# Latent attention of a hybrid encoder: the exponent of a unit in two ScalarE instructions of 512 keys instead of one of 1024

**Profiler page.** The page is one execution under the profiler, slowest core; times in us unless marked ns, Lnnn a source line. Parts: engine busy times, 40 slices in busy tenths (PEclk is TensorE's granted clock), DMA queues, the critical chain, the costliest instruction groups (busy, mean ns, idle before and its releaser), DMA issues.

```text
span 2356.5 us, 29079 instructions
## 1 busy us (share of the span) xinstructions
PE 2235.5 (95%) x11410; PEld 1862.0 (79%) x11410; DVE 1676.9 (71%) x2119; ACT 1017.9 (43%) x1793; POOL 358.7 (15%) x232
## 2 busy tenths in 40 slices
PE   6999998989999999888999999998899999999898
PEld 5888886778888887677888888777788888877777
DVE  4399876984449986797545988679653698877953
ACT  3333334763333333576343343357533334236741
POOL 1222220000121222000111223100011222220000
PEclk8999998999999999899999999989999999999999
DMA  4211111015211111002411111100332111100012
GB/s 153 72 36 50 36 41 36 1 54 189 72 58 41 41 37 49 28 10 96 155 55 63 45 41 36 41 27 19 144 108 72 45 37 41 46 31 28 29 62 90
DMA packets 38806, 136.33 MB, mean 58 GB/s; under 512 B 4720, under 2 KB 5232, under 8 KB 38672
## 3 DMA queue, kind: packets, MB, share of 16 engines
q1 hardware_dynamic: 38672, 134.47, 16.6%
HBM read 116.63 MB, written 17.83 MB: 57 GB/s over the span
## 4 chain that ended last, share of the span: by engine, by line
PE 78%; DVE 15%; ACT 4%; issue 3%; POOL 0%; DMA 0%; SPq 0%; POOLq 0%; ACTq 0%; DVEq 0%
PE ps L523 44%; PE ps L772 14%; PE ps L721 3%; DVE PTb L1194 3%; DVE bnb L1470 3%; PE ps L736 2%; PE ps L756 2%; PE ps L576 2%; PE ps L602 2%; PE ps L590 2%; DVE accC L1276 1%; PE ps L533 1%; PE ps L280 1%; DVE woR L1194 1%; ACT PTb L1082 1%
## 5 line engine op out<-in xcount | busy, mean ns | idle before, releaser
L523 PE MATMUL ps<-hT,stat 128*128 128x512 f32 x4416 | 1059.7, 394 | 1.1 <-POOL stat L831 1.1
L523 PEld LDWEIGHTS ps<-hT,stat 128*128 128x128 f32 x4416 | 818.3, 188 | 166.0 <-POOL stat L831 2.9
L1276 DVE SCALAR_TENSOR_TENSOR accC<-uC,parT,accC 128x1024 f32<-128x1024 f32 x240 | 421.3, 1793 | 2.6
L831 POOL TENSOR_TENSOR stat<-raw,stat 128x1024 fp32r<-128x1024 f32 x92 | 249.9, 2717 | 939.6 <-ACT stat L913 939.6
L772 PE MATMUL ps<-woR,catR 128*128 128x512 f32 x1536 | 353.4, 390 | 13.3 <-DVE catR L1194 13.3
L772 PEld LDWEIGHTS ps<-woR,catR 128*128 128x128 f32 x1536 | 286.9, 188 | 72.9 <-DVE catR L1194 14.1
L736 PE MATMUL ps<-ident,Pb 128*128 128x128 f32 x1024 | 139.8, 280 | 44.9 <-ACT Pb L1074 44.4
L736 PEld LDWEIGHTS ps<-ident,Pb 128*128 128x128 f32 x1024 | 118.7, 144 | 79.6 <-ACT Pb L1074 70.1
L1074 ACT ACTIVATE Pb<-ps,bnb 128x1024 f32<-128x1024 f32 x128 | 142.9, 1116 | 87.8 <-DVE bnb L1470 87.2
L1194 DVE TENSOR_TENSOR PTb<-ps,PTb 128x512 fp32r<-128x512 f32 x256 | 164.2, 681 | 21.9 <-ACT PTb L1082 21.4
L1470 DVE TENSOR_REDUCE bnb<-ps 128x1 f32<-128x1024 f32 x128 | 156.2, 1220 | 32.2 <-PE ps L721 31.3
(11 more groups left out here) (190 smaller groups left out, 2828.1 us busy)
## 6 DMA issues: line engine op xcount, KB each, us to landing
raw<-w_in SPq DMA_DIRECT2D x100, 512.0 KB, 3.5
y<-xs SPq DMA_DIRECT2D x32, 512.0 KB, 2.6
raw<-w_out SPq DMA_DIRECT2D x24, 512.0 KB, 3.4
xs<-x SPq DMA_DIRECT2D x16, 512.0 KB, 3.5
xs<-y SPq DMA_DIRECT2D x16, 512.0 KB, 3.5
xd<-x SPq DMA_DIRECT2D x8, 512.0 KB, 10.1
ropeT<-rope SPq DMA_DIRECT2D x4, 1024.0 KB, 5.8
rawX<-w_out SPq DMA_DIRECT2D x8, 512.0 KB, 4.2
```

The source lines that it names most:

```text
L523: last = mm(ps[:, 2 * (c % 2) + h, :], w[:, a, k, :], hT[:, h, b, k, :], start=(k == 0 and (a, b) == (0, 0)), stop=(k == KD - 1 and (a, b) ...
L831: pool.tensor_tensor(dst[:, 1], src, dst[:, 0].bitcast(F32), ALU.subtract).then_inc(q["wlo"], 1)
L1276: last_tap[j] = conv.add(stt(accC[:, j, :], uC[:, j, t:t + T], w, accC[:, j, :], ALU.mult, ALU.add))
```

**Old kernel.**

| what | value |
|---|---|
| time, median of 3 runs | 2358.07 us (2357.99 to 2358.46) |
| profiled execution, its own time | 2358.34 us |
| profiled execution, span from first to last instruction | 2356.5 us |
| busy: TensorE, VectorE, ScalarE, GpSimd | 2235.5, 1676.9, 1017.9, 358.7 us |
| latent attention of the first pass | about 392 to 524 us of the span |

**Reference program.**

```python
q = (_rmsnorm(q_lat, g_q) @ w_q_up).reshape(bsz, s, MLA_HEADS, MLA_NOPE + MLA_ROPE)
kv = (_rmsnorm(kv_lat, g_kv) @ w_kv_up).reshape(bsz, s, MLA_HEADS, MLA_NOPE + MLA_V)
...
sc = (jnp.einsum('bqhd,bkhd->bhqk', qn_b, k_nope)
      + jnp.einsum('bqhr,bkr->bhqk', qr_b, k_rot)).astype(jnp.float32) * scale
p = jax.nn.softmax(sc, axis=-1).astype(v.dtype)
return jnp.einsum('bhqk,bkhd->bqhd', p, v)
```

**Patch.** The exponent of a unit is computed by two instructions of 512 keys each, each with its own row sum (bsm has two columns a unit) and its own be_ok signal, so that be_ok counts to 2 NB a pass. b_transpose waits for be_ok ahead of each half instead of ahead of both. b_scores waits for the second half of the unit two before, as it waited for that whole unit. b_recip first adds the two sums of each of its two units and waits for its own addition, then takes the reciprocal.

```diff
-        bsm = sm("bsm", NB)
+        bsm = sm("bsm", 2 * NB)
...
-                 "bs_mm": NB, "bm_ok": NB, "be_ok": NB, "br_ok": NB // 2, "bt_mm": 2 * NB, "bpt_hi": 2 * NB, "bpt_lo": 2 * NB,
+                 "bs_mm": NB, "bm_ok": NB, "be_ok": 2 * NB, "br_ok": NB // 2, "bt_mm": 2 * NB, "bpt_hi": 2 * NB, "bpt_lo": 2 * NB,
...
-                            pe.wait_ge(*got("be_ok", u - 1))
+                            pe.wait_ge(*got("be_ok", 2 * u - 2))
...
-                        pe.wait_ge(*got("be_ok", u + 1))
                         for half in range(2):
+                            pe.wait_ge(*got("be_ok", 2 * u + half + 1))
...
-                        act.activation(Pb[:, u % 2, :], pair(u), ACT.Exp, bias=bnb[:, u:u + 1], accum_out=bsm[:, u:u + 1]).then_inc(q["be_ok"], 1)
+                        for half in range(2):
+                            cols = slice(half * HALF, (half + 1) * HALF)
+                            act.activation(Pb[:, u % 2, cols], pair(u)[:, cols], ACT.Exp, bias=bnb[:, u:u + 1],
+                                           accum_out=bsm[:, 2 * u + half:2 * u + half + 1]).then_inc(q["be_ok"], 1)
...
-                        dve.wait_ge(*got("be_ok", 2 * w + 2))
-                        dve.reciprocal(brc[:, 2 * w:2 * w + 2], bsm[:, 2 * w:2 * w + 2]).then_inc(q["br_ok"], 1)
+                        dve.wait_ge(*got("be_ok", 4 * w + 4))
+                        own.add(tt(brc[:, 2 * w:2 * w + 2], bsm[:, 4 * w:4 * w + 4:2], bsm[:, 4 * w + 1:4 * w + 4:2], ALU.add))
+                        own.wait()
+                        dve.reciprocal(brc[:, 2 * w:2 * w + 2], brc[:, 2 * w:2 * w + 2]).then_inc(q["br_ok"], 1)
```

**Estimate beforehand.** It took TensorE to bound some stretches and ScalarE with VectorE the others. 12 x 0.25 + 4 x 0.18 - 0.6 = 3.1 us a pass, 12.5 in four, gave 2370.6 us, range 2361 to 2380.

**Outcome.** New time over old: 1.0047, so close to no change.

| | time, median (lowest to highest) | profiled execution: time, span |
|---|---|---|
| before | 2357.62 us (2357.09 to 2358.46, 6 runs) | 2358.34, 2356.5 us |
| after | 2368.51 us (2366.76 to 2371.32, 6 runs) | 2371.17, 2369.4 us |

The ratio is 1.0047, 95% interval 1.0034 to 1.0060: 10.9 us slower, where 12.5 were predicted. The profiled execution of after is at the long end of its runs; I come back to that under the clock, in the account of the prediction.

The account below looks back on a forecast made before the run.

Parts of the forecast that it names:

- the clock: Rival: TensorE idles more in the last third's ring and its clock falls, 14 us on top, 2385; chance 0.06.
- early half, first units: First four transposes start 0.43 us sooner, cutting TensorE's waits ahead of units 0 and 2: 0.6 us a pass gained.
- gapless stretches: Two stretches where TensorE works without a gap: the added ScalarE and VectorE costs are hidden, nothing paid.
- steps 9 and 17: Next head's keys stand between exponent and b_hi, VectorE waits for ScalarE: 2 e + 2 d a pass.
- steps 12 and 20: VectorE works without waiting, so the added addition counts: 2 d a pass.
- ring, four couples: Units 21 to 29, closed ScalarE-VectorE loop without TensorE: two exponents each, 8 e; period 8.0 to 8.2 us instead of 7.57.
- units 29 and 31: End of the stage, one exponent each before b_hi: 2 e a pass, which nothing gives back.
- e: Extra ScalarE time for one exponent in two instructions: 0.25 us, bounds 0.11 to 0.45.
- d: VectorE's added addition ahead of the reciprocal: 0.18 us a couple where VectorE is the path, at least 0.07 if hidden.
- only VectorE pays: Rival: ScalarE has slack, so only the addition counts, in nine places, 1.0 us a pass: 2362; chance 0.12.
- the early half pays throughout: Rival: TensorE's 44.4 us of waits for exponents are on the path, half or more come back: 2336; chance 0.07.

Follow-up runs that it names:

- the filler: 24 unused matmuls on TensorE between the last b_out and the output product: added to after, 2360.36 us; added to before, 2353.72 us.
- the second taking of before with the filler: Before with the same 24 unused matmuls, run again beside two other kernels: 2355.03 us, ratio 0.9981.
- the kernel with four units split: After, with only units 0 to 3 of each pass taking their exponent in two instructions, all others as in before: 2358.82 us, ratio 1.0003.
- The kernel without the early half: After, with the first half of the transposes waiting for both sums: 2381.84 us, ratio 1.0104.
- the moved b_half: b_half put ahead of the exponent at odd steps from 21 on: in after 2359.06 us, in before 2359.93 us.

**Why the prediction was right, and where its terms were not.**

Before and after can't be laid over each other as they are, since the half clock at the stage's start differs. The two kernels with the filler can: in the first pass both run that start at 1.00, and the filler comes behind the stage. (Before with the filler has a half-clock stretch from 466 to 469 us, between b_max(19) and b_max(21); it takes 9.10 us there, as before does without one.) Starts of b_max, less that of b_max(0), in us:

| | b_max(4) | 8 | 10 | 11 | 13 | 17 | 19 | 21 | 29 | 31 | catR |
|---|---|---|---|---|---|---|---|---|---|---|---|
| before, filler | 12.26 | 25.39 | 32.06 | 38.67 | 45.76 | 59.31 | 69.50 | 78.59 | 108.87 | 115.47 | 122.08 |
| after, filler | 11.42 | 24.81 | 31.58 | 38.53 | 45.80 | 59.75 | 70.18 | 79.48 | 111.13 | 117.98 | 124.82 |
| difference | -0.84 | -0.58 | -0.48 | -0.14 | 0.04 | 0.44 | 0.68 | 0.89 | 2.26 | 2.51 | 2.74 |

2.74 us a pass, where 3.1 were predicted. Four such passes make 11.0 us, but that is a sum at equal clock and not a measured time: the medians of these two kernels lie 6.6 us apart, 5.3 with the second taking of before with the filler, and the 10.9 us between before and after hold clock as well (below). Term by term:

| term, a pass | predicted | measured | from |
|---|---|---|---|
| early half, first units | -0.6 | -0.68 | unit 8 of the kernel with four units split: 24.71 - 25.39 |
| gapless stretches | 0 | 0.60 | 4 to 10 (0.36) and 13 to 17 (0.40), less 0.16 that is in the line above |
| steps 9 and 17 | 0.86 | 0.58 | 10 to 11, 17 to 19 |
| steps 12 and 20 | 0.36 | 0.39 | 11 to 13, 19 to 21 |
| ring, four couples | 2.0 | 1.37 | 21 to 29 |
| units 29 and 31 | 0.5 | 0.48 | 29 to 31, 31 to catR |
| sum | 3.1 | 2.74 | |

- **e and d** held: 0.24 and 0.18, for 0.25 and 0.18. One of the two rows behind e was misread: the 1028 ns of L919 are a tanh out of PSUM and not a copy, and e came out all the same.
- **The early half** was worth what was said at the start of the stage. It was said to work by TensorE's two waits there going; they did not go whole (unit 2's weight loads still wait 0.40 and 0.25 us in after), the transposes started sooner.
- **The ring** is the mis-sized term: 0.34 us a couple, not 0.5. The step that failed is "the early half does not help, since b_hi(23) starts when b_half's two copies are done and not when the transposes are". It starts when both are, and before they ended together. With the early half the transposes fell out of it, and b_half's gap to b_hi shrank by 0.11. The kernel without the early half has 2.26 us from exponent to b_hi, 0.25 more than before: e in full.
- **The gapless stretches** are the step that was wrong: "hidden by TensorE", argued from busy shares. For the first couple of the first stretch, 6.67 us in before and 6.66 in after by the starts of L751, it held; the next two took 6.73 and 6.78 us, against 6.66 and 6.65. In the second stretch VectorE had no slack inside the couple: its combine ended just as TensorE came to L751. There d went onto the loop whole, and leaving the addition out brought TensorE's 0.89 us back. Of the 0.60 the addition is 0.48. The Trainium skill, "Perfetto Trace Analysis", section "Identifying the Most-Contended Engine", warns that TensorE's matmul busy share doesn't say how near its limit it is, and has the share of weight loads read instead; the rows bear that out, 17.00 to 16.91 in the one and 15.25 to 14.87 in the other. The last 0.12 of the 0.60 were not traced.
- **Steps 9 and 17**: VectorE's waits for b_hi grew to only 0.51 and 0.89, from 0.38 and 0.84; 0.28 us less than predicted. The kernel without the addition tells which part: e is paid in full, 0.24 at each, and d only at step 9, 0.10 of 0.36.
- **The clock** was a rival, put in the ring. There it stayed at 1.00. It fell behind the stage instead, at the output product, and was gained at the stage's start, where unit 4 comes 1.82 us sooner after b_max(0) than before (11.92 for 13.74) and not 0.84 as at equal clock. In the profiled executions both count: stages 1.75, 1.80, 1.83 and 1.25 us longer, the rest of a pass 1.55 to 1.61 longer, 13.0 in all, against 12.9 in the spans. So only 6.6 of the 13.0 lie in the stage, where the prediction had all of its 12.5; the other 6.3 are the new half clock behind it, which the prediction did not have. At the start of the stages the clock gave 4.3 us back (10.96 less 6.63). That the total comes near the forecast is therefore partly luck: the forecast had neither the 4.3 nor the 6.3. The cost at equal clock, 2.74 us a pass for 3.1, is not luck as a whole, but two of its terms were off in opposite directions, the gapless stretches by 0.60 and the ring by 0.63. In its runs after's time goes from 2366.76 to 2371.32, the mean granted clock from 0.990 down to 0.982: the profiled execution is one of the two longest.

The rival "only VectorE pays" is out by e on the ring's path; "the early half pays throughout" needed b_hi free of b_half, which the moved b_half then gave it: 2368.5 to 2359.1.

What stays open: why half-clock stretches come at some places of a pass and not at others. With the filler, before lost the one at 394 us of the first pass, before any filler had run, and in its second profile the first two passes started the stage at full clock (unit 4 at 12.26) and the last two not (13.66, 13.70). Nothing here says how to choose the order of work so that they stay away.

**What to carry to other kernels.**

Splitting an instruction so that its consumer can start early pays only where nothing else ends at the same moment: ask of a waiting instruction what the second-latest thing is, and move both, or neither. Split only where the consumer is on the path; elsewhere the second instruction and read-out, 0.24 us here, are paid for nothing. And before costing an addition at nothing behind a busy engine, follow the other engine's loop through one period, since a full row of matmuls can hide that it has no slack left.

**What was not expected of the hardware.**

- 24 matmuls without a use (3.04 us by their rows) in a gap of TensorE made after 8.2 us faster (8.9 with each set against its own runs of before) and before 3.0 to 4.6 us faster, work that the result doesn't need.
- One kernel's executions can spread by more than the change is worth: before with the filler, 2346.34 to 2358.70 us on one chip.
- Eight transposes are drawn 1.03 us long where the next group can follow after 0.88 us, so 0.15 us of waiting in front of that group leaves no idle time in the row.
